# Sixteen gate tiles: the sigmoid taken at the PSUM eviction, one step later, in place of a separate pass

### Which function is being tuned?

```python
proj = jnp.einsum('bsd,dc->bsc', h, w_in)
qa, ka, va, qi, ki, wi, qb, kvb, gb, gate_a, gate_b = jnp.split(proj, SPLIT_POINTS, axis=-1)
...
o_a = dsa_attention(qa, ka, va, qi, ki, wi)
...
o_b = nsa_attention(qb, rope(qb, positions), k_cmp, v_cmp, k_slc, v_slc, k_win, v_win, nsa_gates,
                    pe_k, w1_k, w2_k, pe_v, w1_v, w2_v)
merged = jax.nn.sigmoid(gate_a) * (o_a @ w_br_a) + jax.nn.sigmoid(gate_b) * (o_b @ w_br_b)
return merged @ w_out
```

### What does the change do?

In `att1_act` the gate eviction moves from step `s == 4` to `s == 5`, and applies `Sigmoid` in place of `Copy`. The `act_hi` behind it moves along. In `mixE_act` the sixteen in-place sigmoids go. VectorE now waits for `gate` in place of `sgate`. TensorE's and VectorE's programs in the attention are unchanged.

```diff
--- before.py
+++ after.py
@@ -906,12 +906,12 @@
                 m, s = gate_of(t)
-                if m is not None and s == 4:
+                if m is not None and s == 5:
                     e.wait_ge(*mm(("tile", gate_t[m])))
                     e.wait_ge(*dv(("hpE", 7)))
                     if m >= 14:
                         e.wait_ge(*mm(("sc", 23)))
-                    e.go.activation(gates1[m], ps[7][:], ACT.Copy).then_inc(*e.inc(ev, ("gate", m)))
+                    e.go.activation(gates1[m], ps[7][:], ACT.Sigmoid).then_inc(*e.inc(ev, ("gate", m)))
                     if m + 2 < 16:
                         act_hi(e, gate_t[m + 2])
@@ -1143,22 +1143,14 @@
-            def sigmoid(m):
-                e.wait_ge(*ev(("gate", m)))
-                e.go.activation(gates1[m], gates1[m], ACT.Sigmoid).then_inc(*e.inc(ev, ("sgate", m)))
-
...
-            for m in (0, 8):
-                sigmoid(m)
             for j in range(16):
                 e.wait_ge(*mm(("tile", yE_t[j])))
                 act_hi(e, yE_t[j] + 2)
-                if j < 14:
-                    sigmoid(j // 2 + 1 + 8 * (j % 2))
@@ -1196,7 +1188,7 @@
                 e.wait_ge(*mm(("tile", yE_t[2 * m])))
-                e.wait_ge(*ev(("sgate", 8 + m)))
+                e.wait_ge(*ev(("gate", 8 + m)))
```

### Where does the old version spend its time?

One profiled execution on the slowest core, in us unless ns is written; L12 is line 12 of the kernel. 1 busy time (PEld: TensorE's weight loads), 2 busy tenths in 40 slices (PEclk: granted clock), 3 DMA queues, 4 the chain that ended last, 5 costly groups with the idle time before them and its releaser, 6 DMA issues.

```text
span 2993.6 us, 29418 instructions
## 1 busy us (share of the span) xinstructions
PE 2677.3 (89%) x11760; PEld 1923.5 (64%) x11760; DVE 1565.7 (52%) x2840; ACT 1010.6 (34%) x1723; POOL 15.8 (1%) x20
## 2 busy tenths in 40 slices
PE   6989998979994989978994999949989999999997
PEld 2566777633432645556873888837768878778786
DVE  5226764457557466778536444475553323343534
ACT  1024454321113322332433333324663334442232
POOL 0000000000000000000000000000000000000000
PEclk9988999989997988989997999979999999999999
DMA  6111002198982200021320232121213143122220
GB/s 176 42 43 31 29 15 85 57 372 358 371 358 84 88 22 15 15 85 56 113 105 35 85 113 85 57 71 61 68 57 113 57 112 86 69 85 85 85 83 31
DMA packets 178749, 295.99 MB, mean 99 GB/s; under 512 B 26160, under 2 KB 120752, under 8 KB 170416
## 3 DMA queue, kind: packets, MB, share of 16 engines
q1 hardware_dynamic: 175088, 282.52, 27.0%
q0 software_dynamic: 2304, 8.39, 0.7%
q10 hardware_dynamic: 1216, 3.15, 0.3%
HBM read 288.79 MB, written 4.19 MB: 98 GB/s over the span
## 4 chain that ended last, share of the span: by engine, by line
PE 54%; DVE 10%; ACT 3%; issue 1%; DVEq 0%; ACTq 0%
PE ps L316 15%; PE ps L318 15%; PE ps L317 15%; PE ps L324 7%; DVE arena L1864 3%; PE ps L1935 2%; DVE t L369 1%; DVE t L353 1%; PE ps L339 1%; DVE t L2186 0%; PE ps L2018 0%; DVE arena L2168 0%; PE ps L1957 0%; ACT L2595 0%; DVE ws0l L302 0%
## 5 line engine op out<-in xcount | busy, mean ns | idle before, releaser
L302 DVE TENSOR_TENSOR ws0l<-w,ws0h 128x1024 fp32r<-128x1024 f32 (+2 forms) x125 | 135.4, 1083 | 128.8 <-ACT ws0h L294 128.5
L302 DVE TENSOR_TENSOR ws1l<-w,ws1h 128x1024 fp32r<-128x1024 f32 (+1 forms) x124 | 137.7, 1110 | 119.1 <-ACT ws1h L294 119.1
L1864 DVE SCALAR_TENSOR_TENSOR arena<-arena 128x512 f32<-128x512 f32 x240 | 180.3, 751 | 7.4
L324 PE MATMUL ps<-arena 128*128 128x512 f32 (+11 forms) x440 | 145.4, 511 | 27.4 <-DVE arena L1984 23.0
L294 ACT ACTIVATE ws0h<-w 128x1024 fp32r<-128x1024 f32 (+2 forms) x125 | 117.8, 943 | 127.8 <-PE ps L318 124.0
L294 ACT ACTIVATE ws1h<-w 128x1024 fp32r<-128x1024 f32 (+1 forms) x124 | 119.4, 963 | 111.4 <-PE ps L318 104.3
L302 DVE TENSOR_TENSOR ws2l<-w,ws2h 128x1024 fp32r<-128x1024 f32 (+1 forms) x94 | 102.1, 1086 | 89.3 <-ACT ws2h L294 89.3
L1535 PE MATMUL ps<-w,arena 128*64 128x512 f32 x512 | 129.5, 643 | 20.4 <-issue 19.0
L324 PE MATMUL ps<-t,con 128*128 128x512 f32 (+1 forms) x68 | 46.1, 773 | 107.3 <-DVE t L353 86.7
L316 PE MATMUL ps<-hpc_hi,ws0h 128*128 128x512 f32 x320 | 128.1, 400 | 6.1 <-DVE ws0l L302 4.0
L316 PE MATMUL ps<-hpc_hi,ws1h 128*128 128x512 f32 x328 | 130.9, 399 | 1.5 <-issue 1.5
(11 more groups left out here) (533 smaller groups left out, 6142.2 us busy)
## 6 DMA issues: line engine op xcount, KB each, us to landing
w<-in_w_gate_up SPq DMA_DIRECT2D x32, 2048.0 KB, 12.1
w<-in_w_in SPq DMA_DIRECT2D x37, 1024.0 KB, 5.6
w<-in_w_down SPq DMA_DIRECT2D x32, 1024.0 KB, 11.4
w<-in_w_ff SPq DMA_DIRECT2D x16, 2048.0 KB, 8.1
w<-in_w_in SPq DMA_DIRECT2D x13, 2048.0 KB, 7.8
w<-in_w_in SPq DMA_DIRECT2D x48, 512.0 KB, 5.2
w<-in_w_branch SPq DMA_DIRECT2D x6, 2048.0 KB, 7.7
w<-in_w_out SPq DMA_DIRECT2D x4, 2048.0 KB, 7.8
```

The costliest lines, as they stand in the source:

```text
L302: e.go.tensor_tensor(p[1], tiles[t][1], p[0].bitcast(F32), ALU.subtract).then_inc(*e.inc(lo, ("lo", t)))
L324: i = e.go.matmul(bank, lt, rt, start=j == 0, stop=j == n - 1)
L1864: i = e.go.scalar_tensor_tensor(out=cv[:, m, :], in0=ureg[:, m % 2, k:k + 512], scalar=cw[:, m, k:k + 1], in1=cv[:, m, :], op0=ALU.mult, o ...
```

### What were the times without the change?

| | |
|---|---|
| Median of 3 runs | 2993.07 us (2988.62 to 2995.61) |
| The profiled execution's own time | 2995.61 us |
| Its span in the profile | 2993.6 us |
| TensorE busy | 2677.3 us (89%) |
| VectorE busy | 1565.7 us (52%) |
| ScalarE busy | 1010.6 us (34%) |
| Mean granted TensorE clock | 0.943 |

### What was predicted before the run?

TensorE, busy 89% of the span, was taken as the bound. Waits 42, tail 1 and clock 36 made +79 us on the profiled 2995.6, 3075; 2.5 above the median and a shave of 4 led to 3068, range 3022 to 3115.

### Faster or slower?

The edit cost 2.6% of the run time.

The changed kernel takes 3069.68 us (median of four runs, 3068.59 to 3072.71) against 2992.76 us of the kernel before in the same comparison. The ratio is 1.0261, with a 95% interval of 1.0244 to 1.0276: slower by 77 us. The execution profiled took 3073.17 us.

The account below looks back on a forecast made before the run.

Parts of the forecast that it names:

- Stops: Attention: TensorE waits for the late eviction of `ps[7]`, 15 x 2.8 = 42 us, plus 1 us at the tail.
- Second load at nothing: Attention: the table load before the next `Exp` is hidden by VectorE's low half and row minimum, 0 us; uncovered 1.28.
- Clock: Attention: TensorE's clock falls after 0.65 x 15 = 10 waits at 3.6 us each, 36 us; bounds 0 and 85.
- Merge at nothing: Merge: removing 11.2 us of ScalarE sigmoids and a load gains 0, since TensorE's products hide them.
- eviction at nothing: Attention: `Copy` and `Sigmoid` out of PSUM both take some 0.6 us for 128x512, so price 0.
- DMA at nothing: Transfers: none moves by more than the stages do, so price 0.
- Stops without a fall of the clock: Rival, attention: TensorE waits for the bank but keeps its full clock, 2993 + 43 = 3036; chance 0.20.
- The clock stays down: Rival, attention: each clock fall lasts as long as at 270 to 288 us, 43 + 85 gives 3121; chance 0.12.
- a drain: Rival, table loads: idle time around each load; chance 0.04, size not in the text given.
- ScalarE's slack swallows most of it: Rival, attention: VectorE holds TensorE back later anyway, so 15 us of waits and few clock falls, 3015; chance 0.06.
- faster: Rival: the merge gives back ScalarE's 11.2 us and the attention hides the loads, 2982 at best; chance within 0.06 shared.
- does nothing: Rival: one table serves both functions, no loads are made, eviction 1.5 us late, 22 us, 3015; chance within 0.06 shared.

Follow-up runs that it names:

- The experiments with one half each: Two runs: changed kernel with the sigmoid back at `s == 4`, ratio 1.0102; kernel before with only its copy moved to `s == 5`, ratio 1.0096.
- the fillers: Changed kernel plus eight useless TensorE products ahead of each of 15 waits for the bank, 3040.84 us, ratio 1.0110; with four products, 3045.37 us, ratio 1.0154.
- without the pass: Kernel before with the merge's sixteen in-place sigmoids left out and the eviction still a copy at `s == 4`: 2999.1 us, ratio 1.0001.
- the kernel that freed VectorE: Changed kernel with `act_hi` of tile m+2 back at `s == 4` and the sigmoid left at `s == 5`: 3075.6 us, ratio 1.0219.

### Why the prediction held, and where it was off

The forecast was 3068, the median is 3069.7. That closeness is partly luck, as the terms show, and a single execution can move by some 6 us through the clock.

- **Stops.** 15 x 2.8 = 42 us was forecast; the profile has 15 stops of 41.1 us together. Tile 0: 2.5 forecast, 2.67 measured. Tile 8: 3.0 and 2.95. Tile 12: 2.9 and 2.71. They ranged from 0.57 us (tile 3, in a stretch at a clock of 0.50 already, where TensorE is slower to come: the gate matmuls were 0.42 us apart at 0.50, 0.23 at 1.00) to 3.70. No second stop came behind, as worked out. The one new stop beside the fifteen is the tail's: the load and the sigmoid of tile 15 hold a copy back by 1.02 us, forecast at 1. The experiments with one half each confirm the composition: the eviction one step too late (21 us of stops alone) plus a load.

```profile
550.27 1.28 ACT L914 ACT_TABLE_LOAD   x1
...
552.70 1.10 PE L324 MATMUL ps<-arena,t 128*128 128x64 f32 x8 [1.02 <-ACT t L683]
```

- **Second load at nothing.** Right in 14 of the 15 tiles, with 0.26 to 2.3 us of wait for VectorE behind the load; in the last, which has no `act_hi`, the exponential starts right behind its load. It depends on VectorE being held by the same sigmoid: with the sigmoid at `s == 4` that cover is gone, the exponential starts 0.01 us behind the load, and the load is part of a 1% loss.
- **Clock.** This term was mis-sized in its parts. I forecast 10 falls at 3.6 us each, 36 us; by the clock alone the loss was 50 - 9 = 41 us. From 232 to 546 us there are 14 stretches at 0.50, 99 us together, and 12 of them begin within or just behind a stop at the bank; the kernel before had one, of 17 us. So 13 new falls cost 41 / 13 = 3.2 us each. The share of 13 in 20, taken from the whole kernel, was too low for this stage, where it was 12 in 13; why was not tested. No run shows the 3.6 us, nor a common price of falls elsewhere near it: by the mean clock of its 8 us a fall elsewhere lost (1 - 0.79) x 8 = 1.7 us or (1 - 0.65) x 8 = 2.8 us, the one in this stage lost 8.5, and a value between them was picked. That it came near is luck. The direction is shown by the fillers: with them the clock stays up and 29 us or more come back.
- **Sum.** 41 + 41 = 82 us, but the attention grew by 73.6. So some 8 us of stops and low clock cost nothing. Some 5 of them are counted twice: 9.6 us of the time at the low clock lay within the stops, as in the row of 417.9 us above, and half of that is no loss. I had shaved 4 for another reason, stretches where VectorE sets the pace; whether there are any is not shown. The clock term was 5 us too small, the overlap 4 us too small, and the two cancelled.
- **Merge at nothing, eviction at nothing, DMA at nothing.** Right: ratio 1.0001 without the pass; 0.597 us for a sigmoid out of PSUM against some 0.592 for the copy; no new wait for a transfer.
- **The rivals.** "Stops without a fall of the clock" would have been 3036. The fillers show nearly that kernel: with the clock held it is 1.1% above the kernel before. "The clock stays down" did not come: the falls ended within 17 us at most. The chance of 0.04 for a drain, that is idle time around each load, is excluded: the load starts 0.01 us behind the copy's end and the sigmoid 0.01 us behind the load, and all 16 loads at L914 have 0.3 us of idle time ahead of them together. "ScalarE's slack swallows most of it" is excluded by the 41.1 us of stops, "faster" and "does nothing" by the 31 loads and the time. "VectorE's lateness" is excluded by the kernel that freed VectorE and stayed at 1.0219.

### What carries over to other kernels?

Before moving an operation to a less busy engine, or out of a pass of its own, ask who waits at the new place and for how long it has been free there; a share of 34% says nothing on it. Here a pass that nobody waited for was exchanged for a load and a step of lateness in front of a single PSUM bank. And where TensorE sets the pace, count a stop for its length and ask what clock it may take with it: here that was about as much again (41 us of stops, 41 us of clock, 73.6 us in all).

### What was not expected of the hardware?

Short stops of TensorE took the granted clock with them, and the longer ones more often: 12 of 13 stops of 2.6 to 3.7 us in the changed kernel, 5 of 13 of 1.2 to 2.3 us with the move alone, none of 13 of 0.6 to 1.7 us with eight fillers. Filling 0.9 of 2.7 us with four products, 0.23 us each, brought the clock from 0.83 to 0.96. But the length of a stop is not all: two executions of the same attention differed in whether the clock fell at 270 us. Useless matmuls made a kernel faster: 1.0110 against 1.0261.
